# Gate and up products of two feed-forward layers in two passes, 512 columns and 256 columns

## The edit

In the first two feed-forward layers the high and low activations lie side by side in one tensor (`opa`, `opb`), 512 columns for each feature tile. Steps 1 to 21 multiply the high weights by all 512 columns in one product and then the low weights by the 256 high columns: 16 products of 512 and 16 of 256 columns. Gate and up now take a whole bank each, columns 0 to 255 for two of the three products and 256 to 511 for the third, so that a step has two banks and two steps fit. Step 0 keeps products of 256 columns, in another order. ScalarE copies the second half of both banks to `gu`, VectorE adds the first half, then scales. In the steady loop ScalarE splits the next weights before silu, and VectorE puts the two parts of `ada_pair` in between.

```diff
-    opa_hi = sb("opa_hi", [P, KT, T], F32R)
-    opa_lo = sb("opa_lo", [P, KT, T], F32R)
+    opa = sb("opa", [P, KT, 2 * T], F32R)
+    opa_hi, opa_lo = opa[:, :, 0:T], opa[:, :, T:2 * T]
...
     # ScalarE, one step
-                act.wait_ge(gu_made, s4 + (d0 + r + 1))
...
                 if f < 2:
-                    act.activation(g, g, ACT.Silu).then_inc(silu_made, 1)
+                    act.wait_ge(g_done, s4 + (g0 + r + 1))
+                    if not first or d0 + r >= 2:
+                        act.wait_ge(hid_lo_made, s4 + (d0 + r - 1))
+                    act.activation(gu[:, r % 2, :, :], gate_and_up(r)[:, :, T:2 * T], ACT.Copy).then_inc(cross_copied, 1)
                 else:
-                    act.activation(g, g, ACT.Silu, bias=shift_cols(r % 2)[:, 0:1]).then_inc(silu_made, 1)
+                    silu()
                 if not tail and not ahead:
                     ...
+                if f < 2:
+                    silu()
...
     # VectorE, one step
-                product = gate_and_up(r)[:, :, 0:T] if f == 2 else pair(gbank(g0 + r))
+                product = gate_and_up(r)[:, :, 0:T]
+                if f < 2:
+                    dve.wait_ge(cross_copied, s4 + (d0 + r + 1))
+                    dve.tensor_tensor(gu[:, r % 2, :, :], product, gu[:, r % 2, :, :], ALU.add).then_inc(gu_summed, 1)
+                    dve.wait_ge(gu_summed, s4 + (d0 + r + 1))
+                    product = gu[:, r % 2, :, :]
                 dve.tensor_tensor(gu[:, r % 2, :, :], product,
                                   rstd[:, :].unsqueeze(1).to_broadcast([P, 2, T]), ALU.mult).then_inc(gu_made, 1)
+                with_ada = f < 2 and not tail and not ahead
+                if with_ada:
+                    ada_pair(f, i, r, (0,))
...
+                if with_ada:
+                    ada_pair(f, i, r, (1,))
...
-                if f < 2:
-                    if not tail and not ahead:
-                        ada_pair(f, i, r)
...
     # TensorE
+        def product(g, parts, x, k, cols, start=False):
+
+            for a in range(2):
+                mm = pe.matmul(gate_and_up(g)[:, a, cols], parts[:, g % 2, k, a * P:(a + 1) * P], x[:, k, cols],
+                               start=start, stop=(k == KT - 1), skip_group_check=True)
+            return mm
+
+        def opening_step(g, x, hi_ready, ready):
+
+            pe.wait_ge(g_hi_made, g + 1)
+            pe.wait_ge(g_lo_made, g + 1)
+            pe.wait_ge(g_evac, evacs(g - 3))
+            for k in range(KT):
+                hi_ready(k)
+                product(g, g_hi, x, k, HI_COLS, start=(k == 0))
+                product(g, g_lo, x, k, HI_COLS)
+            for k in range(KT):
+                ready(k)
+                mm = product(g, g_hi, x, k, LO_COLS)
+            mm.then_inc(g_done, 1)
+
+        def wide_step(g, x, n):
+
+            pe.wait_ge(g_hi_made, n)
+            for k in range(KT):
+                product(g, g_hi, x, k, BOTH_COLS, start=(k == 0))
+            pe.wait_ge(g_lo_made, n)
+            for k in range(KT):
+                mm = product(g, g_lo, x, k, HI_COLS)
+            mm.then_inc(g_done, 1)
...
-                    pe.wait_ge(hid_made, FT * f + g - first + 1)
+                    pe.wait_ge(gu_summed, FT * (f + 1))
...
-            g_step(g0, hi, lo, ready, hi_ready=hi_ready)
             if f == 2:
+                g_step(g0, xin_hi, xin_lo, ready, hi_ready=hi_ready)
                 sum_squares(norm)
-            g_step(g0 + 1, hi, lo, no_wait, late_lo=True)
-            if f < 2:
+                g_step(g0 + 1, xin_hi, xin_lo, no_wait, late_lo=True)
+            else:
+                opening_step(g0, x, hi_ready, ready)
+                pe.wait_ge(g_evac, evacs(g0 - 1))
+                wide_step(g0 + 1, x, g0 + 2)
                 sum_squares(norm)
...
             def both(i, r, s):
 
-                pe.wait_ge(g_hi_made, i * 4 + (g0 + r + 3))
-                pe.wait_ge(g_lo_made, i * 4 + (g0 + r + 3))
                 if f == 2:
+                    pe.wait_ge(g_hi_made, i * 4 + (g0 + r + 3))
+                    pe.wait_ge(g_lo_made, i * 4 + (g0 + r + 3))
                     pe.wait_ge(gu_made, i * 4 + (d0 + r + 1))
-                elif s is None or s >= 2:
-                    pe.wait_ge(hid_made, i * 4 + (d0 + r - 1))
+                    g_step(g0 + r + 2, xin_hi, xin_lo, no_wait, waited=True)
                 else:
-                    g_free(g0 + s + 2 - 4)
-                g_step(g0 + r + 2, hi, lo, no_wait, waited=True)
+                    pe.wait_ge(gu_summed, i * 4 + (d0 + r + 1))
+                    wide_step(g0 + r + 2, x, i * 4 + (g0 + r + 3))
                 d_step(i, r, s)
```

More of the change, by code:

```diff
@@ L203, in layer_kernel @@
     over_b = ExitStack()
-    opb_hi = sb("opb_hi", [P, KT, T], F32R, on=over_b)
-    opb_lo = sb("opb_lo", [P, KT, T], F32R, on=over_b)
+    opb = sb("opb", [P, KT, 2 * T], F32R, on=over_b)
+    opb_hi, opb_lo = opb[:, :, 0:T], opb[:, :, T:2 * T]
     d_raw = sb("d_raw", [P, 2, 2, D], on=over_b)
@@ L281, in layer_kernel @@
     c_copied = sem("c_copied")
+    cross_copied, gu_summed = sem("cross_copied"), sem("gu_summed")
     gu_made, gate_scaled, k_copied, r_turned = sem("gu_made"), sem("gate_scaled"), sem("k_copied"), sem("r_turned")
@@ L377, in gate_and_up @@
         return ps[:, 4 + 2 * (g % 2):6 + 2 * (g % 2), :]
+    HI_COLS, LO_COLS, BOTH_COLS = slice(0, T), slice(T, 2 * T), slice(0, 2 * T)
     def kv_tiles(s):
@@ L743, in step, with silu @@
                 g = gu[:, r % 2, 0, :]
-                act.wait_ge(gu_made, s4 + (d0 + r + 1))
+                def silu():
+                    act.wait_ge(gu_made, s4 + (d0 + r + 1))
+                    if f < 2:
+                        act.activation(g, g, ACT.Silu).then_inc(silu_made, 1)
+                    else:
+                        act.activation(g, g, ACT.Silu, bias=shift_cols(r % 2)[:, 0:1]).then_inc(silu_made, 1)
                 if f < 2:
-                    act.activation(g, g, ACT.Silu).then_inc(silu_made, 1)
+                    act.wait_ge(g_done, s4 + (g0 + r + 1))
+                    if not first or d0 + r >= 2:
+                        act.wait_ge(hid_lo_made, s4 + (d0 + r - 1))
+                    act.activation(gu[:, r % 2, :, :], gate_and_up(r)[:, :, T:2 * T], ACT.Copy).then_inc(cross_copied, 1)
                 else:
-                    act.activation(g, g, ACT.Silu, bias=shift_cols(r % 2)[:, 0:1]).then_inc(silu_made, 1)
+                    silu()
                 if not tail and not ahead:
@@ L1251, in split_d, with ada_pair @@
                               ALU.subtract).then_inc(d_lo_made, 1)
-        def ada_pair(f, i, q):
+        def ada_pair(f, i, q, parts=(0, 1)):
             m0 = 24 * f + q
-            dve.wait_ge(ada_loaded[q % 2], i * 32 + 16 * (m0 // 2 + 1))
             acc = ada_acc[:, bass.ds(i * 512 + 3072 * f, 512)]
-            for half in range(2):
+            for half in parts:
+                if half == 0:
+                    dve.wait_ge(ada_loaded[q % 2], i * 32 + 16 * (m0 // 2 + 1))
                 k, raw = 2 * q + half, ada_raw[:, q % 2, half, :]
@@ L1970, in both_squares, with ffn @@
             mm.then_inc(ss_done, 1)
-        def ffn(f, norm, hi, lo, ready, hi_ready):
+        def ffn(f, norm, x, ready, hi_ready):
             g0, d0 = FFNS[f], FT * f
-            g_step(g0, hi, lo, ready, hi_ready=hi_ready)
             if f == 2:
+                g_step(g0, xin_hi, xin_lo, ready, hi_ready=hi_ready)
                 sum_squares(norm)
-            g_step(g0 + 1, hi, lo, no_wait, late_lo=True)
-            if f < 2:
+                g_step(g0 + 1, xin_hi, xin_lo, no_wait, late_lo=True)
+            else:
+                opening_step(g0, x, hi_ready, ready)
+                pe.wait_ge(g_evac, evacs(g0 - 1))
+                wide_step(g0 + 1, x, g0 + 2)
                 sum_squares(norm)
@@ L2053, in _ @@
         if last_stage >= 2:
-            ffn(0, 1, opa_hi, opa_lo, a_filled("n1"), a_hi_filled("n1"))
+            ffn(0, 1, opa, a_filled("n1"), a_hi_filled("n1"))
         if last_stage >= 3:
@@ L2278, in _ @@
         if last_stage >= 4:
-            ffn(1, 3, opb_hi, opb_lo, filled(opb_made, B_FILL["n3"]), filled(opb_hi_made, B_FILL["n3"]))
+            ffn(1, 3, opb, filled(opb_made, B_FILL["n3"]), filled(opb_hi_made, B_FILL["n3"]))
         if last_stage >= 5:
@@ L2480, in _ @@
         if last_stage >= 7:
-            ffn(2, 6, xin_hi, xin_lo, filled(xin_made, 0), filled(xin_hi_made, 0))
+            ffn(2, 6, None, filled(xin_made, 0), filled(xin_hi_made, 0))
     return ctx
```

## What the kernel has to compute

```python
def swiglu(h, w_gu, w_down):
    g, u = jnp.split(h @ w_gu, 2, axis=-1)
    return (jax.nn.silu(g) * u) @ w_down

# in each of the two layers of the first block
h = h + swiglu(rms_norm(h, f_norm[layer]), f_w_gu[layer], f_w_down[layer])
```

## The kernel as it stood

| what | value |
|---|---|
| time, median of 3 runs | 966.72 us (965.94 to 967.09) |
| span of the profiled execution | 967.0 us |
| TensorE matmul busy | 952.0 us, 98% (7852 instructions) |
| VectorE busy | 712.7 us, 74% |
| ScalarE busy | 489.3 us, 51% |
| chain of waits, share on TensorE | 89% |
| granted TensorE clock | 9 tenths or more in every slice |
| high weights by high activations of steps fed by opa (L1909) | 864 products, 228.7 us |
| down products (L1987) | 1584 products, 442.4 us |

### One profiled run, no edit

The page is one execution under the profiler, slowest core; times in us unless marked ns, Lnnn a source line. Parts: engine busy times, 40 slices in busy tenths (PEclk is TensorE's granted clock), DMA queues, the critical chain, the costliest instruction groups (busy, mean ns, idle before and its releaser), DMA issues.

```text
span 967.0 us, 19359 instructions
## 1 busy us (share of the span) xinstructions
PE 952.0 (98%) x7852; PEld 918.1 (95%) x7852; DVE 712.7 (74%) x1135; ACT 489.3 (51%) x717; POOL 86.6 (9%) x132
## 2 busy tenths in 40 slices
PE   8999999999999999899999999999999999999998
PEld 8999999999999888589999999999999999999998
DVE  5896877777759878968777777699876676565654
ACT  6344744433447547847344434447667555433441
POOL 6000000000000042420000000020000000000000
PEclk9999999999999999999999999999999999999999
DMA  8756768686845762037586868436344357564621
GB/s 273 264 175 220 259 197 294 232 295 197 289 149 163 238 218 88 1 132 261 182 291 227 293 221 286 152 105 199 99 166 159 109 170 259 176 218 133 234 67 44
DMA packets 129836, 186.99 MB, mean 193 GB/s; under 512 B 6384, under 2 KB 100976, under 8 KB 129776
## 3 DMA queue, kind: packets, MB, share of 16 engines
q1 hardware_dynamic: 122000, 159.69, 50.2%
q0 software_dynamic: 6912, 25.17, 7.4%
q10 hardware_dynamic: 864, 1.29, 0.4%
HBM read 185.09 MB, written 1.05 MB: 192 GB/s over the span
## 4 chain that ended last, share of the span: by engine, by line
PE 89%; DVE 4%; ACT 3%; DMA 2%; issue 1%; SPq 1%; DVEq 0%; ACTq 0%
PE ps L1909 46%; PE ps L1987 19%; PE ps L1905 13%; PE ps L1907 4%; DMA g_raw<-in_a_w_in 2%; ACT g_hi L679 1%; PE ps L2117 1%; PE ps L2064 1%; PE ps L2182 1%; PE ps L2197 1%; DVE g_lo L1186 0%; ACT opb_hi L697 0%; SPq L522 0%; ACT e_odd L893 0%; PE ps L2309 0%
## 5 line engine op out<-in xcount | busy, mean ns | idle before, releaser
L1909 PE MATMUL ps<-opa_hi,g_hi 128*128 128x256 f32 x864 | 228.7, 286 | 0.7 <-ACT g_hi L679 0.4
L1909 PE MATMUL ps<-opa_lo,g_hi 128*128 128x256 f32 x864 | 220.7, 283 | 0.0
L1909 PE MATMUL ps<-opa_hi,g_lo 128*128 128x256 f32 x864 | 181.4, 283 | 0.0
L1304 DVE TENSOR_TENSOR g_lo<-g_raw,g_hi 128x2048 fp32r<-128x2048 f32 x54 | 123.8, 2293 | 69.0 <-ACT g_hi L753 69.0
L1909 PEld LDWEIGHTS ps<-opa_hi,g_hi 128*128 128x128 f32 x864 | 165.4, 191 | 4.0 <-issue 2.9
L1909 PEld LDWEIGHTS ps<-opa_lo,g_hi 128*128 128x128 f32 x864 | 162.3, 192 | 0.1
L1987 PE MATMUL ps<-hid_hi,d_hi 128*128 128x256 f32 x528 | 147.6, 279 | 0.1
L1987 PE MATMUL ps<-hid_hi,d_lo 128*128 128x256 f32 x528 | 147.5, 279 | 0.0
L1987 PE MATMUL ps<-hid_lo,d_hi 128*128 128x256 f32 x528 | 147.3, 279 | 0.0
L1186 DVE TENSOR_TENSOR g_lo<-g_raw,g_hi 128x2048 fp32r<-128x2048 f32 x54 | 123.6, 2290 | 31.7 <-ACT g_hi L679 28.7
L1909 PEld LDWEIGHTS ps<-opa_hi,g_lo 128*128 128x128 f32 x864 | 138.7, 192 | 0.0
(11 more groups left out here) (339 smaller groups left out, 1811.0 us busy)
## 6 DMA issues: line engine op xcount, KB each, us to landing
g_raw<-in_f_w_gu SPq DMA_DIRECT2D x44, 1024.0 KB, 8.8
ada_raw<-in_w_ada POOLq DMA_DIRECT2D x48, 512.0 KB, 6.2
d_raw<-in_f_w_down SPq DMA_DIRECT2D x22, 1024.0 KB, 5.2
g_raw<-in_w_in SPq DMA_DIRECT2D x14, 1024.0 KB, 8.3
g_raw<-in_w_gate SPq DMA_DIRECT2D x11, 1024.0 KB, 7.3
g_raw<-in_w_up SPq DMA_DIRECT2D x11, 1024.0 KB, 9.8
d_raw<-in_w_down SPq DMA_DIRECT2D x11, 1024.0 KB, 5.2
g_raw<-in_a_w_in SPq DMA_DIRECT2D x8, 1024.0 KB, 7.6
```

What stands on the lines that cost most here:

```text
L1304: dve.tensor_tensor(part_view(g_lo, g0 + r, True), raw_cols(c % 2, r % 2, True), part_view(g_hi, g0 + r, True).bitcast(F32), ALU.subtract) ...
L1909: mm = pe.matmul(pair(b)[:, a, :], wt[:, a * P:(a + 1) * P], xt, **st)
```

## A guess before measuring

TensorE was taken to bound the two changed layers. From 966.7 us, wide products save 14.8 us and idle time at the two heads adds 7.8 us: about 960 us, range 954 to 969.

## Timing with the edit

New time over old: 1.0064, so slower.

The changed kernel takes 972.54 us (median of 4, 971.18 to 974.59), the kernel before 966.33 us beside it: a ratio of 1.0064, interval 1.0048 to 1.0080. It is slower by 6.2 us, where 960 us was forecast. The traces differ by about the same amount: spans of 967.0 and 972.9 us. The trace of the changed kernel is that of the longest of its four executions.

The account below looks back on a forecast made before the run.

Parts of the forecast that it names:

- TensorE sets the time in these layers: In the two changed feed-forward layers TensorE is busy 98% of the span and carries 89% of the chain of waits.
- The head stands still for 3.9 us in each layer: At each changed layer's start, the third step waits for step one's banks to be emptied: 7.8 us more in all.
- What follows the wait was taken as running at its old pace: After each layer's opening wait, the forecast counted only the idle time, 7.8 us in all, with no slower products behind it.
- A product of 512 columns costs 217 ns: In 21 steps of each layer, sixteen wide products a step each save 22 ns against two narrow ones: 14.8 us less.
- VectorE and ScalarE can carry more work in the loop for nothing: In the steady loop VectorE gets 0.7 us more a step, covered by 1.3 us of waiting each: no cost.
- The outcome on the other side: Wide products cost twice narrow ones, so only the idle stretches at the heads remain: 974.5 us; slower by over 0.2%: 0.14.
- The saving at which it comes out even: Over both layers, 13 ns saved by each wide product would balance the idle time at the heads.

## Afterwards

### Why the prediction was wrong

The changed kernel is slower, 972.54 us against 966.33, because at the head (the start) of each changed layer the third step now waits for banks that used to be free, and because TensorE comes out of this wait at half its clock. What the wide products, those of 512 columns, save is less than these two costs together. With the sum of the first step made early, which takes the wait away and leaves the rest, the kernel took 964.3 us, 8.2 us less than the changed one and 2.3 us less than the kernel before. With that wait alone put into the kernel before, it took 976.9 us, 10.2 us more than that kernel. Point by point:

- TensorE sets the time in these layers. Right: its only new wait of note is 7.3 us at the two heads, and the loop has none.
- The head stands still for 3.9 us in each layer, 7.8 us in all. Right: 3.7 us each. ScalarE's root, its split of weights and its copy ended at 116.6 us, VectorE's addition at 117.4 us, and the third step began at 117.5 us. VectorE's reciprocal, which the prediction did not name here, ended at 116.65 us and would have held the addition as long.
- What follows the wait was taken as running at its old pace. This step was missing and is one of the two that failed. The granted clock was 0.50 (1.2 GHz) behind 3.67 us of idle time, and the first sixteen wide products took 6.50 us instead of 3.81, and 6.73 instead of 3.89 in layer two: 5.5 us in the profiled execution, the longest of four. With TensorE kept busy by idle products through the same wait, the same group took 3.92 us and the kernel 968.8 us, 3.8 us less by the medians. The Trainium skill, "TensorE: Matmul & The Clock Gate", Part 1, states that the array's clock drops to 1.2 GHz when it has been idle and comes back after renewed activity; the trace agrees, with 0.50 behind the wait and 1.00 in the loop.
- A product of 512 columns costs 217 ns against two of 240 ns together, 22 ns saved, 14.8 us in all. This term of the sum was mis-sized, and it is the other failure. The wide product takes 228 ns in layer one and 233 ns in layer two; two narrow ones take 240 and 237. A step gains 0.20 and about 0.07 us, 5.8 us in all, and with the wide products split again the kernel lost 5.1 us, to 977.7 us. The 217 ns came from plain float32 products of 256 columns at 216 ns each, read as two passes. They still take 216 ns after the change, but they did not stand for a product of 512 columns in the type F32R that the layers use. The Trainium skill, same page, section "Back-to-back issue gap", gives about 216 ns for an isolated product of 512 columns and about 131 ns in a stream of weight loads and products. Here, with a weight load for each product, the trace shows 228 and 233 ns, above both figures, and the measurement decides.
- VectorE and ScalarE can carry more work in the loop for nothing. Right: with the wide products split and all the added work kept, a step took 8.56 us in layer one, as in the kernel before.
- The outcome on the other side was named as 974.5 us, by way of a wide product that saves nothing. The time came near it by another way, which is luck: width saves 5.1 to 5.8 us, and the half clock costs 3.8 to 5.5 us.
- The saving at which it comes out even was put at 13 ns a wide product. That sum is off: 7.8 us over 672 products is 11.6 ns. The measured savings, 12 ns in layer one and 4 ns in layer two, are 8 ns on average, so width would not have paid for the wait alone either.

With the measured terms the sum is 966.3 + 7.3 (waiting) + 5.5 (clock, as in the profiled execution) - 5.8 (width) = 973.3 us, beside 972.5 measured. With the 3.8 us that the medians give the clock it is 971.6 us.

### What to carry to other kernels

When a change frees a buffer later, follow the first use of it after every stage boundary, not only the loop: here four banks in turn became two pairs, the loop had room, and the head did not. A wait of several microseconds on TensorE may cost more than its length, because the granted clock falls behind it; price it with the first products after it, and move the release ahead of unneeded work, or, if it can't be moved, fill it. Here both were done: 8.2 us less with the release moved, 3.8 us less with the wait filled. Take the pace of a wider product from a row of the same type and weights, or treat its gain as uncertain: here an unlike row made the gain look 2.6 to 2.9 times what it is (14.8 us against 5.8 and 5.1).

### What the runs showed of the hardware

- The pace of one and the same product depends on the stage: 256 columns follow each other every 120 ns in layer one and every 118 to 119 ns in layer two of the kernel before, while 512 columns take 228 ns in layer one and 233 ns in layer two of the changed one, so the order is reversed. The two variants of the changed kernel that kept the wide products, with the first sum made early and with the wait filled, show the same wide figures. The two layers read different tensors; no run told whether that is the reason.
- Twice the columns took less than twice the time: 12 ns less in layer one (228 against 240 ns) and 4 ns less in layer two (233 against 237 ns). A float32 instruction of 256 columns took 216 ns. Where the differences come from was not isolated.
- Behind a wait of 3.5 to 3.7 us on TensorE the granted clock was 0.50 in all six such waits of three traces, with wide products and without; how long it stayed there was not the same each time. Behind shorter waits it differed from one execution to the next: at the same place between the layers a wait of 2.13 us in the kernel before and one of 1.84 us in the changed one came ahead of a clock of 0.53, while in the kernel before with the wait at the head added, 2.10 us there left it at 1.00.
- 14 small products whose results are thrown away, 28 instructions that take 3.29 us in each of two waits, made a kernel faster by 3.8 us.
